# Blocks of products moved into a differential attention, its norm and a layer norm

## The edit

It makes the second half of the attention's values (`late_values`, in two parts of two token tiles) inside `da`, between the first score steps; the first half of the memory's values in `da_norm`, between the sums of squares and the spreading of the norm over the partitions, with five of the eight spreads moved into the first pair of `w_out`; and two of the four pairs of memory keys in a new stage `keys` behind layer norm (0, 1), ahead of the queries. The order of the weight slabs follows. In that layer norm VectorE makes the low parts of the last three chunks, and GpSimd those of the first five. In both cross-attentions the value products of head 2 go to banks 2 and 3, and some exponentials come earlier in ScalarE's order.

```diff
-    "da_project": dict(slab=24, prod=16, took=2, rin=16, rcp=16, roped=16),
+    "da_project": dict(slab=20, prod=12, took=1, rin=16, rcp=16, roped=16),
-    "da": dict(qk=24, ...), "da_norm": dict(gst=8, ...), "xa_project": dict(slab=24, prod=16, took=10),
+    "da": dict(slab=4, prod=5, took=2, qk=24, ...), "da_norm": dict(slab=4, prod=4, took=1, gst=8, ...),
+    "keys": dict(slab=4, prod=2, took=2), "xa_project": dict(slab=16, prod=10, took=7),
-        order += [("ln", l, 1), ("xa_rest" if l else "xa_project", l, 0), ("xa", l, 0), ...
+        order += [("ln", l, 1)] + ([] if l else [("keys", l, 0)])
+        order += [("xa_rest" if l else "xa_project", l, 0), ("xa", l, 0), ...
+        def value_home(hd):
+            return 2 if hd == 2 else 6
 # GpSimd
             def norm(st):
+                keyed = st["kind"] == "ln" and (st["layer"], st["which"]) == (0, 1)
+                if keyed:
+                    low(st["slab"] + RING)
+                    low(st["slab"] + RING + 1)
-                for c in range(KC):
+                for c in range(KC - 3 if keyed else KC):
                     ...
+                if keyed:
+                    low(st["slab"] + RING + 2)
+                    low(st["slab"] + RING + 3)
 # TensorE
+                def high_between(k):
+                    between(k)
+                    high_in(k)
...
+                if between is not None:
+                    two(0, high_between)
+                    two(1)
 def group_stats
+                token_major(st["slab"], st["took"], 4, mh, ml, MT, T, None)
                 pe.wait_ge(S["grs"], st["grs"] + 1)
-                for j in range(n):
-                    ...
+            def group_spread(st, j, spread_m):
+                if j >= 2:
+                    pe.wait_ge(S["gused"], st["gused"] + j - 1)
+                nc.tensor.matmul(bank[2 + j % 2][:], spread_m[:, j * P:(j + 1) * P], rstd_r[:], ...)
             def w_out(st):
-                products(st, st["slab"], st["took"], st["prod"], 4, st["xl"] - KC)
+                def spread_ahead(k):
+                    if k + 3 < NH:
+                        group_spread(norm_st, k + 3, dspread_r)
+                products(..., between=spread_ahead if norm_st["kind"] == "da_norm" else None, resumed=...)
 def da_project
                 token_major(st["slab"] + 16, st["took"], 4, xh, xl, TT, T, None)
-                pe.wait_ge(S["rin"], st["rin"] + 16)
-                pe.wait_ge(S["rcp"], st["rcp"] + 16)
-                token_major(st["slab"] + 20, st["took"], 0, xh, xl, TT, T, None)
+            def late_values(st, nth):
+                pe.wait_ge(took_a, st["took"] + nth)
+                pe.wait_ge(took_v, st["took"] + nth)
+                for s in range(4):
+                    pe.wait_ge(w_low, st["slab"] + s + 1)
+                    for c in (2 * s, 2 * s + 1):
+                        for t in (2 * nth, 2 * nth + 1):
+                            part(bank[6 + t % 2][:], ((xh[:, c, ts], b_h), (xh[:, c, ts], b_l)), c == 0, False)
+                            last = part(bank[6 + t % 2][:], ((xl[:, c, ts], b_h),), False, c == KC - 1)
+                    if nth or s == 3:
+                        last.then_inc(prod, 1)
 def da
-                for i in range(3):
-                    score_step(0, i)
+                score_step(0, 0)
+                score_step(0, 1)
+                pe.wait_ge(took_a, st["took"])
+                pe.wait_ge(took_v, st["took"])
+                pe.wait_ge(S["dp_v"], st["dp_v"])
+                nc.tensor.matmul(bank[5][:, 0:2], mean_m, lam[:, 0:2], ...).then_inc(S["dp_p"], 1)
+                late_values(st, 0)
+                score_step(0, 2)
+                score_step(1, 0)
+                late_values(st, 1)
                 for u in range(NH):
-                    if more:
+                    if more and u:
                         score_step(u + 1, 0)
+            def keys_ahead(st):
+                for j in range(2):
+                    pe.wait_ge(w_low, st["slab"] + 2 * j + 2)
+                    pair(st["slab"] + 2 * j, j, mh, ml, MEM).then_inc(prod, 1)
             def xa_project(st):
-                products(..., 4, st["xl"] - KC)
-                products(st, st["slab"] + 8, st["took"] + 4, st["prod"] + 4, 4, None, mh, ml, MEM, resumed=True)
-                for half in range(2):
-                    token_major(st["slab"] + 16 + 4 * half, st["took"], 4 + 2 * half, mh, ml, MT, T, None)
+                products(..., 4, st["xl"] - KC, resumed=True)
+                products(st, st["slab"] + 8, st["took"] + 4, st["prod"] + 4, 2, None, mh, ml, MEM, resumed=True)
+                token_major(st["slab"] + 12, st["took"], 6, mh, ml, MT, T, None)
 def values_of (cross-attention)
-                    if hd:
-                        pe.wait_ge(S["oe"], st["oe"] + 2 * hd)
+                    if hd == 1:
+                        pe.wait_ge(S["oe"], st["oe"] + 2)
+                    elif hd == 2:
+                        pe.wait_ge(S["ex"], st["ex"] + 16)
+                    elif hd == 3:
+                        pe.wait_ge(S["oe"], st["oe"] + 4)
 # ScalarE
+            def keys_pair(st, j):
+                act.wait_ge(prod, st["prod"] + j + 1)
+                high(st["slab"] + 2 * j + RING)
+                high(st["slab"] + 2 * j + RING + 1)
+                nc.scalar.copy(xk[:, 2 * j + 1, :], bank[2 * j + 1][:, 0:MEM]).then_inc(took_v, 1)
+                nc.scalar.copy(xk[:, 2 * j, :], bank[2 * j][:, 0:MEM]).then_inc(took_a, 1)
 def norm
+                    if (st["kind"], st["layer"], st["which"]) == ("ln", 0, 1) and c in (0, 3):
+                        keys_pair(st, 0 if c == 0 else 1)
                     act.wait_ge(S["v"], st["v"] + c + 1)
 def da
+                exps(0, 0)
+                exps(0, 1)
+                late_value(0)      # waits for the first part, copies one tile to dv
+                exps(0, 2)
+                exps(1, 0)
+                late_value(1)
                 for u in range(NH):
                     ...
+                    if u < 4:
+                        high(st["slab"] + u + RING)
 def da_norm
                 group_rstd(st)
+                copy_tiles(st["slab"], st["prod"], 4, MT, xv[:, :, 0:512], T)
 def xa
-                        if u + 1 < 4:
-                            one(u + 1, t)
+                        for early in ((0,), (1,), (2, 3), ())[t] if u + 1 < 4 else ():
+                            one(u + 1, early)
 # VectorE
 def norm, layer norm (0, 1)
+                    dve.wait_ge(S["hn"], st["hn"] + KC)
+                    dve.wait_ge(S["xl"], st["xl"] + KC - 3)
+                    for c in range(KC - 3, KC):
+                        lower(st, c, h[:, c, :])
 def da
                 mix(0, 0)
+                mix(0, 1)
+                late_value(0)
                 peaks(0, 2)
-                mix(0, 1)
                 for u in range(NH):
                     peaks(u + 1, 0)
                     mix(u, 2)
+                    if u == 0:
+                        late_value(1)
 def da_norm
                 lower(st, NH - 1, dq[:, NH - 1, :])
+                copy_tiles(st["prod"], 4, MT, xv[:, :, 0:512], T)
 # weight slabs, layer 0
-            w_o (8), queries (8), memory keys (8), memory values, halves 0 and 1 (4 + 4)
+            memory values, half 0 (4), w_o (8), memory keys (4), queries (8), memory keys (4), memory values, half 1 (4)
```

More of the change, by code:

```diff
@@ L119, in plan @@
             order += [("pool", l, 0)]
-        order += [("ln", l, 1), ("xa_rest" if l else "xa_project", l, 0), ("xa", l, 0), ("split", l, 2), ("w_out", l, 2),
+        order += [("ln", l, 1)] + ([] if l else [("keys", l, 0)])
+        order += [("xa_rest" if l else "xa_project", l, 0), ("xa", l, 0), ("split", l, 2), ("w_out", l, 2),
                   ("ln", l, 2), ("ffn_in", l, 1), ("ffn_out", l, 1), ("ln", l, 3)]
@@ L504, in _ @@
                     lows(st["slab"] + 5 * RING, 2 * NF - 4 * RING)
-                elif after["slab"] > st["slab"]:
+                elif after["slab"] > st["slab"] and st["kind"] != "keys":
                     lows(st["slab"] + RING, min(after["slab"] + RING, n_slabs) - st["slab"] - RING)
@@ L560, in pair, with products @@
                 return last
-            def products(st, slab, ticket, step, pairs, split_base, act_h=xh, act_l=xl, w=T, resumed=False):
+            def products(st, slab, ticket, step, pairs, split_base, act_h=xh, act_l=xl, w=T, resumed=False, between=None):
                 if not resumed:
@@ L572, in low_in, with two @@
                     pe.wait_ge(S["xl"], split_base + k + 1)
-                def two(i):
+                def high_between(k):
+                    between(k)
+                    high_in(k)
+                def two(i, high_in=high_in):
                     for j in range(2):
@@ L582, in two @@
                         pair(slab + 2 * j, j, act_h, act_l, w, *two_steps).then_inc(prod, 1)
-                if pairs == 2:
```

(135 more changed lines are left out.)

13 lines of the change are left out of this document (6 added, 7 removed).

## The program it belongs to

```python
def diff_attention(x, w_qkv, w_o, lam_q, lam_k, subln_g, cos, sin, lam_init):
    q, k, v = jnp.split(x @ w_qkv, 3, axis=-1)      # 8 heads, q and k in two halves of 64, v of 128
    q, k = rope(q, c5, s5), rope(k, c5, s5)
    lam = exp(sum(lq[0] * lk[0])) - exp(sum(lq[1] * lk[1])) + lam_init
    ...
        p = jax.nn.softmax(s, axis=-1)              # causal
        a = p[:, :, 0] - lam * p[:, :, 1]
        return jnp.einsum('bhqk,bkhe->bqhe', a, v)
    o = o * lax.rsqrt(jnp.mean(jnp.square(o), axis=-1, keepdims=True) + LN_EPS)
    o = o * subln_g * (1.0 - lam_init)
    return o.reshape(B, S, H * 2 * dk) @ w_o

def memory_cross_attention(x, mem, wq, wkv, wo):    # 4 heads of 256
    q = x @ wq
    k, v = jnp.split(mem @ wkv, 2, axis=-1)
    p = softmax(q @ k.T * XA_HEAD_DIM ** -0.5)
    return (p @ v).reshape(B, S, D_MODEL) @ wo

    # second block, layer 0
    x = layer_norm(a * x + 0.5 * swiglu_ffn(x, ...), ...)
    x = layer_norm(a * x + diff_attention(x, ...), ...)
    x = layer_norm(a * x + memory_cross_attention(x, mem, ...), ...)
    x = layer_norm(a * x + 0.5 * swiglu_ffn(x, ...), ...)
```

## The kernel as it stood

| what | value |
|---|---|
| median of 3 runs | 3155.91 us (3143.96 to 3160.8) |
| profiled execution's own time | 3158.22 us |
| its span | 3156.4 us |
| mean granted TensorE clock | 0.983 |
| TensorE busy | 3015.1 us, 96% of the span |
| VectorE, ScalarE, GpSimd busy | 37%, 37%, 43% |

### Its profile

One profiled execution on the slowest core, in us unless ns is written; L12 is line 12 of the kernel. 1 busy time (PEld: TensorE's weight loads), 2 busy tenths in 40 slices (PEclk: granted clock), 3 DMA queues, 4 the chain that ended last, 5 costly groups with the idle time before them and its releaser, 6 DMA issues.

```text
span 3156.4 us, 58646 instructions
## 1 busy us (share of the span) xinstructions
PE 3015.1 (96%) x24188; PEld 2788.4 (88%) x24188; DVE 1156.7 (37%) x1898; ACT 1157.6 (37%) x1958; POOL 1354.7 (43%) x648
## 2 busy tenths in 40 slices
PE   7999898999899999999899899999999999999998
PEld 7987588987589999897488799998999988789997
DVE  2636742736743120344652611103111063631103
ACT  4334633334633322364534422223222154332222
POOL 5432245532144544443055344444445445254443
PEclk9999999999999999999899999999999999999999
DMA  5211023211023223222024122232323332123231
GB/s 198 74 67 48 8 80 121 74 64 52 8 81 108 93 93 106 87 86 76 1 80 134 54 87 93 93 100 70 101 96 100 100 108 93 48 79 100 93 102 59
DMA packets 72012, 261.48 MB, mean 83 GB/s; under 512 B 8000, under 2 KB 8512, under 8 KB 70848
## 3 DMA queue, kind: packets, MB, share of 16 engines
q1 hardware_dynamic: 69776, 249.92, 24.5%
q10 hardware_dynamic: 2096, 9.57, 0.9%
HBM read 257.36 MB, written 2.10 MB: 82 GB/s over the span
## 4 chain that ended last, share of the span: by engine, by line
PE 86%; DVE 9%; ACT 2%; issue 2%; POOL 1%; DMA 0%; ACTq 0%; DVEq 0%; POOLq 0%
PE bank L535 25%; PE bank L517 16%; PE bank L521 16%; PE bank L519 16%; PE bank L680 2%; PE bank L887 1%; PE bank L853 1%; PE bank L1100 1%; DVE small L2252 1%; PE bank L1091 1%; PE bank L869 1%; POOL wl L401 1%; DVE tb L1866 1%; PE bank L933 1%; DVE dpa L2270 1%
## 5 line engine op out<-in xcount | busy, mean ns | idle before, releaser
L401 POOL TENSOR_TENSOR wl<-raw,wh 128x1024 fp32r<-128x1024 f32 x464 | 1155.0, 2503 | 1672.3 <-ACT wh L1205 1672.2
L1205 ACT CAST wh<-raw 128x1024 fp32r<-128x1024 f32 x464 | 472.1, 1047 | 936.2 <-PE bank L521 721.6
L517 PE MATMUL bank<-xh,wh 128*128 128x256 f32 x3168 | 637.3, 283 | 2.5 <-ACT tb L1621 2.5
L519 PE MATMUL bank<-xl,wh 128*128 128x256 f32 x3168 | 624.4, 279 | 0.0
L521 PE MATMUL bank<-xh,wl 128*128 128x256 f32 x3168 | 623.9, 279 | 0.0
L517 PEld LDWEIGHTS bank<-xh,wh 128*128 128x128 f32 x3168 | 481.6, 189 | 15.0 <-issue 14.5
L519 PEld LDWEIGHTS bank<-xl,wh 128*128 128x128 f32 x3168 | 481.9, 189 | 0.0
L521 PEld LDWEIGHTS bank<-xh,wl 128*128 128x128 f32 x3168 | 481.4, 189 | 0.0
L535 PE MATMUL bank<-xh,wh 128*128 128x256 f32 x1952 | 393.7, 284 | 41.1 <-ACT xh L1266 36.9
L535 PE MATMUL bank<-xh,wl 128*128 128x256 f32 x1952 | 389.7, 282 | 0.0
L535 PEld LDWEIGHTS bank<-xh,wh 128*128 128x128 f32 x1952 | 303.1, 193 | 50.3 <-issue 49.0
(11 more groups left out here) (350 smaller groups left out, 3791.5 us busy)
## 6 DMA issues: line engine op xcount, KB each, us to landing
raw<-in_slabs SPq DMA_DIRECT2D x464, 512.0 KB, 3.3
h<-in_x_t SPq DMA_DIRECT2D x8, 256.0 KB, 5.4
w1v<-in_w ACTq DMA_DIRECT2D x2, 1024.0 KB, 4.7
side<-in_pp_w ACTq DMA_DIRECT2D x2, 1024.0 KB, 4.8
out<-h SPq DMA_DIRECT2D x8, 256.0 KB, 2.0
side<-in_w SPq DMA_DIRECT2D x1, 1024.0 KB, 13.2
vt<-in_p_t ACTq DMA_DIRECT2D x2, 512.0 KB, 6.6
side<-in_w ACTq DMA_DIRECT2D x1, 1024.0 KB, 7.1
```

The costliest lines, as they stand in the source:

```text
L401: nc.gpsimd.tensor_tensor(wl[:, n % RING, :], raw[:, n % RING, :], wh[:, n % RING, :], A.subtract).then_inc(w_low, 1)
L517: nc.tensor.matmul(dst[:, c], high_l, high_r[:, c], start=first and n == 0, stop=False)
L519: nc.tensor.matmul(dst[:, c], high_l, low_r[:, c], start=False, stop=False)
L1205: nc.scalar.copy(wh[:, slot, :], raw[:, slot, :]).then_inc(w_high, 1)
```

## A guess before measuring

The prediction took TensorE as the limit almost everywhere where the change acts, with its products moved into waits, not reduced. Its terms, 6 - 1.5 + 7 + 5 + 3, gave about 20 us less, so 3136 us, range 3122 to 3150.

## Timing with the edit

The kernel now needs 0.88% less time.

| what | before | after |
|---|---|---|
| median of 8 runs | 3151.42 us (3143.21 to 3163.63) | 3123.93 us (3118.04 to 3137.57) |
| profiled execution: span | 3156.4 us | 3116.2 us |
| mean granted TensorE clock | 0.983 | 0.986 |

The ratio is 0.9912, with a 95% interval of 0.989 to 0.9935: 27.5 us less, and between 20.5 and 34.7 us by the interval. The forecast was 3136 us, in a range of 3122 to 3150, counted as 20 us off the earlier median of 3155.91. In some executions a feed-forward part that the change doesn't touch takes about 14 us longer, and the profile of before caught one (385.8 us against 372.0), so the 40 us between the two spans aren't the measure of the change.

The account below looks back on a forecast made before the run.

Parts of the forecast that it names:

- The late values: Attention's first two heads: scores start earlier, then VectorE sets the pace as before, saving about 6 us, not 21.6.
- a score step: Attention's start: five score steps of 1.9 us each, counted between the late values' products.
- ScalarE's four casts in the attention: Attention: four weight casts that ScalarE now makes there cost 1 to 2 us, counted as 1.5 in the sum.
- The memory's values in the norm: Differential norm: 96 products, 10.9 us, fill 7.8 us of gaps but delay normalised chunks some 6 us; saved about 7.
- The keys in the layer norm: Layer norm: two key pairs, 10.9 us, fill 6.1 us of waiting for the first high part; saved about 5.
- The cross-attentions: Both layers: value products waited 2.4 us for copies of earlier heads; two other banks for one head save 3 in all.
- the in-order queues: ScalarE, GpSimd and VectorE queues wait for moved blocks, cancelling the saving; ends near 3158 us; chance of within 0.5%: 0.32.
- The sum: Whole kernel: 6 - 1.5 + 7 + 5 + 3, about 20 us saved.

## Review

### Why the prediction was right, and where it was not

The change took 27.5 us off a kernel of 3151 us (ratio 0.9912, interval 0.989 to 0.9935). The main cause is that TensorE, the limit nearly everywhere, got work to do where it had waited: half of the memory's values in the differential norm and two pairs of memory keys in the layer norm. With these two blocks put back, and with them the order of spreads and low parts that goes with them, the stretch from the norm's first sum of squares to the cross-attention's first scores went from 158.2 us to 170.0 (169.1 before the change), with the same products, and TensorE's idle time in it from 5.6 to 15.4 us. The prediction named that mechanism and forecast 20 us less, 3136 us, counted from an earlier median of 3155.91; the time came out 12 us below that. Two of its terms were wrong in size and one of these in its cause too.

- *The late values were to save 6 us, not 21.6, since VectorE sets the pace from the second head on.* Right in kind. The second head's second maximum came 7.9 us earlier, counted from the end of the first half of the values. About 1.5 of these, by an estimate from the two traces, are a higher clock: around the first scores it was granted at 0.62 before and at 1.00 after, and from the first score product to the first maximum it took 2.66 us and 1.50. The forecast had counted 1.9 us for a score step, where at the higher clock the second started 1.4 us after the first.
- *ScalarE's four casts in the attention were to cost 1 to 2 us.* This step failed, in its cause and its size. Four heads took 8.73 us where the others took 7.57: 4.6 us. With GpSimd's four low parts held until the softmax was over and the casts left where they were, every one of them took 7.58 us. What costs is GpSimd: while its subtraction of 2.35 us runs, VectorE's scaling of 128x256 lasts 1.50 us, not 0.34, and ends 0.15 us behind it. The Trainium skill, SBUF — State Buffer, "Who interferes with whom", says that GpSimd has its SBUF ports in common with VectorE's second pair, and that whichever issues first keeps them for its whole instruction; it names `tensor_scalar` among those that can contend, in the modes that use both pairs, and on trn2 not `tensor_reduce`. The trace agrees on both: the scaling was held, and the maxima of 128x128 that ran beside the same low part took 1.41 us as ever. Not every `tensor_scalar` is held: one of a single column (128x1) beside the same low part took 0.21 us, as elsewhere. Net, the attention gained 3.2 us between the two profiles and not 4.5.
- *The memory's values in the norm were to save about 7 us.* Right: the norm and output product became 4.3 us longer (67.5 to 71.8 us), with 10.9 us of products inside: 6.6 us. Here too GpSimd got in VectorE's way: beside a weight slab's low part, VectorE's own low part of 128x512 took 1.98 us and not 0.68, and TensorE then waited 1.1 us for the chunk behind it.
- *The keys in the layer norm were to save about 5 us.* Nearly: from that layer norm's sums to the cross-attention's first scores it is 15.1 us less, of which 10.9 are the values that had moved to the norm: 4.2 us. The same hold shows: VectorE makes three low parts of activations, and the first, started 0.04 us after GpSimd's low part of a weight slab, took 2.85 us where the next two took 0.69; TensorE waits 2.5 us for the last of the three. Putting those in another order was not tried.
- *The cross-attentions were to save 3 us in all.* Too little, the term that missed most: 6.2 us between the two profiles, 5.8 of them idle time of TensorE (4.5 and 5.3 us in the two layers before, 1.6 and 2.4 after). With the old banks and order alone put back it was 4.5 and 5.3 again. The forecast had counted one layer's 2.4 us of waits for the copies of heads, and a little more. There were 4.8 us of them over both layers, and 2.7 us of waits for VectorE's scaled probabilities that it did not count; both are gone, and short waits for ScalarE's copies became 1.7 us longer. Banks and order were put back together, so what each alone is worth was not tested.
- *It would be no faster if the in-order queues pushed the chains back by as much as the blocks save.* They pushed by less. In the layer norm ScalarE reached the first chunk 2.9 us after VectorE had made it, behind the casts and copies for the keys, while TensorE was busy with the second pair of keys. In the norm the factor was ready as early as before, 11.9 us after the first sum of squares; TensorE took it up 6.6 us later because it was still at the moved products, as forecast. And what was given back in the attention, 4.6 us, was no queue but GpSimd in VectorE's way.
- The sum was 20 us; the two profiles show 20.3 in the stretches that changed. That these agree is in part luck: 3 us too little given back in the attention stand against 3 us too little gained in the cross-attentions. The 20.3 lie just below the interval of 20.5 to 34.7 around the measured 27.5; the changed stretches do not show the rest.

One rival would give the same signs: in the gaps the granted clock was below 1 (0.94 over the stretch of the norm and the layer norm, between its levels of 1.2 and 2.4 GHz), so keeping TensorE busy might be the gain itself. With the gaps of the kernel before filled there by 120 products that nothing uses, the clock was granted in full and the stretch took 167.9 us in one run instead of 169.1. The clock is about 1.2 us of its 10.9. In the attention it weighs more, and no run tested it there: of the 3.2 us, 2.7 are shorter busy time of TensorE and only 0.5 idle time, since most of what the late values filled was given back in the four heads that GpSimd slowed (with GpSimd's low parts held, 18.2 us are idle and not 21.7).

### What to carry to other kernels

A block of work that is independent of a norm or a softmax is worth the idle time that it fills there and no more: count the gap, not the block (10.9 us of products in the norm saved 6.6, 21.6 us in the attention 7.9). Look at what the moved block brings along: here the preparation of the weights that follow, on GpSimd, stopped VectorE in the loop that VectorE limits, and holding it until that loop was over cost nothing that the traces show. Waits of one or two microseconds, for a PSUM bank or for another engine's result, repeat with each layer; count them over the whole program before calling them small. And compare TensorE's idle time as well as the length of a stretch: the same cross-attention took 78.2 or 79.9 us in two traces with 1.6 us idle in both.

### What the runs showed of the hardware

In every trace feed-forward parts of one size take 372 us, but some take about 14 us more, in no fixed place: in the kernel before the one at 1794 us, with the low parts held and with the old cross-attention the next, with the gaps filled one ahead of the attention (its stretch took 437 us, 424 before), with the memory blocks put back that one and the last, and in the kernel after none. It isn't the granted clock. The kernel before, in the slow part, and the kernel after, in the same 100 us, both at 1.00 and with TensorE busy all the time:

```profile
1900.00:2000.00 100.00, 100.00 (x851) 100.00 (x850) 18.79 (x18) 25.29 (x34) 45.38 (x18) 1.00 0.29 94
```

```profile
1900.00:2000.00 100.00, 100.00 (x885) 100.00 (x884) 18.84 (x18) 27.00 (x36) 48.44 (x19) 1.00 0.29 99
```

851 products against 885 in the same time, 4% fewer. Cross-attention shows it too: the same 517 products kept TensorE busy for 76.65 us in the kernel after and for 78.35 with the low parts held, both at 1.00. What slows them no run here shows. The eight times of either kernel lie in two groups some 14 us apart, as one such part would make them (before 3143 to 3147 and 3156 to 3164 us, after 3118 to 3125 and 3135 to 3138), and group against group the change is 23 us, nearer to the stretches' 20.3 than the medians' 27.5; which of these executions had a slow part, only a trace of each would show. A slow part is half the size of this change: from a single execution of each kernel, out of the eight of either, the change could have looked like anything from 6 to 46 us.
